# Block-diagonal gate products of an RG-LRU layer on TensorE: from zero-padded 128x128 weights to 64x64 head blocks, with a half swap by DMA

**Profile.** The page is one execution under the profiler, slowest core; times in us unless marked ns, Lnnn a source line. Parts: engine busy times, 40 slices in busy tenths (PEclk is TensorE's granted clock), DMA queues, the critical chain, the costliest instruction groups (busy, mean ns, idle before and its releaser), DMA issues.

```text
span 618.1 us, 8533 instructions; the slowest of 8 cores (610.8 to 618.1 us)
## 1 busy us (share of the span) xinstructions
PE 556.6 (90%) x3118; PEld 493.7 (80%) x3118; DVE 478.9 (77%) x908; ACT 320.5 (52%) x522; POOL 312.3 (51%) x202
## 2 busy tenths in 40 slices
PE   5689999999997998888697589999999999999992
PEld 3259789968997898786576289999999999999981
DVE  0542799999978899999982748878767677677876
ACT  2132665249787987698710724444444444444441
POOL 0025689915853224124014177676665766657465
PEclk7568999979998999899699879999999999999996
DMA  8979995112331343342946025454454444444421
GB/s 239 327 240 298 332 286 204 71 53 87 104 138 34 104 154 153 105 170 68 311 137 248 0 65 175 137 162 145 137 161 137 137 146 136 154 130 140 126 100 68
DMA packets 23482, 94.53 MB, mean 153 GB/s; under 512 B 2704, under 2 KB 2832, under 8 KB 21136
## 3 DMA queue, kind: packets, MB, share of 16 engines
q1 hardware_dynamic: 22432, 90.31, 44.6%
q10 hardware_dynamic: 1008, 3.67, 1.9%
HBM read 92.92 MB, written 1.05 MB: 152 GB/s over the span
## 4 chain that ended last, share of the span: by engine, by line
PE 59%; DVE 23%; ACT 7%; DMA 4%; issue 3%; POOL 2%; SPq 1%; POOLq 0%; DVEq 0%; ACTq 0%
PE ps L559 40%; PE ps L783 8%; PE ps L734 5%; DVE work L1236 4%; DMA work<-w_ada 4%; DVE work L1572 4%; DVE work L1279 3%; DVE work L1269 3%; PE ps L684 3%; DVE work L1265 2%; ACT work L909 2%; ACT work L902 1%; PE ps L613 1%; DVE work L1258 1%; ACT work L1055 1%
## 5 line engine op out<-in xcount | busy, mean ns | idle before, releaser
L1647 POOL TENSOR_TENSOR ring<-work,ring 128x1024 fp32r<-128x1024 f32 x82 | 196.7, 2411 | 204.1 <-ACT ring L839 137.4
L559 PE MATMUL ps<-x,ring 128*128 128x384 f32 (+1 forms) x1344 | 248.4, 344 | 7.7 <-DVE x L1521 4.3
L559 PEld LDWEIGHTS ps<-x,ring 128*128 128x128 f32 x1344 | 241.9, 192 | 15.6 <-issue 9.8
L1572 DVE SCALAR_TENSOR_TENSOR work<-ps,work 128x252 f32<-128x252 f32 (+1 forms) x352 | 167.2, 480 | 57.1 <-ACT work L1082 46.9
L559 PE MATMUL ps<-x,keep 128*128 128x260 f32 (+2 forms) x864 | 116.4, 295 | 7.8 <-DVE work L1236 7.0
L559 PEld LDWEIGHTS ps<-x,keep 128*128 128x128 f32 x864 | 113.2, 194 | 9.9 <-issue 8.9
L839 ACT ACTIVATE ring<-work 128x1024 fp32r<-128x1024 f32 x82 | 86.1, 1054 | 37.0 <-DMA work<-w_mix 15.5
L1668 POOL TENSOR_SCALAR work<-work,mod 128x260 f32<-128x260 f32 x64 | 50.5, 803 | 58.2 <-DMA work<-x_slot 58.2
L1082 ACT ACTIVATE work<-ps,work 128x256 f32<-128x256 f32 x44 | 24.9, 565 | 69.0 <-PE ps L559 69.0
L1223 DVE SCALAR_TENSOR_TENSOR work<-ps,pars,work 128x384 f32<-128x384 f32 x100 | 55.2, 608 | 0.8
L684 PE MATMUL ps<-work 128*128 128x256 f32 (+2 forms) x176 | 47.8, 425 | 6.9 <-DVE work L1236 5.6
(11 more groups left out here) (173 smaller groups left out, 536.8 us busy)
## 6 DMA issues: line engine op xcount, KB each, us to landing
work<-w_up SPq DMA_DIRECT2D x44, 512.0 KB, 4.2
work<-w_ada SPq DMA_DIRECT2D x32, 512.0 KB, 8.9
work<-w_mix SPq DMA_DIRECT2D x24, 512.0 KB, 7.8
work<-w_down SPq DMA_DIRECT2D x22, 512.0 KB, 4.2
work<-x_slot SPq DMA_DIRECT2D x8, 1040.0 KB, 5.7
work<-w_ada SPq DMA_DIRECT2D x8, 1024.0 KB, 20.1
work<-gate ACTq DMA_DIRECT2D x7, 512.0 KB, 4.0
work<-rows SPq DMA_DIRECT2D x2, 1024.0 KB, 7.2
```

The lines of the kernel that those rows point to most:

```text
L559: mm = pe.matmul(dst, w[:, a, k * P:(k + 1) * P], x[:, b, k, lo:lo + n], start=k == 0 and i == 0, stop=k == KT - 1 and i == 2)
L1572: v.scalar_tensor_tensor(out=part, in0=z_of(p, s)[:, dr:dr + OWN // GRID_W, at:at + w], scalar=tap_w[:, p, s, k:k + 1], in1=part, op0=ALU. ...
L1647: g.tensor_tensor(hi[:, 1], land[LAND_OF[i]], hi[:, 0].bitcast(F32), ALU.subtract)\
```

**Timings so far.**

| | us |
|---|---|
| time, median of 2 runs | 621.08 (619.13 and 623.04) |
| profiled execution's own time | 619.94 |
| its span, slowest core | 618.1 (cores 610.8 to 618.1) |
| PE busy (matmul) | 556.6 (90%) |
| VectorE busy | 478.9 (77%) |
| ScalarE busy | 320.5 (52%) |
| GpSimd busy | 312.3 (51%) |
| gate matmuls, line 684: PE busy | 47.8, 176 instructions |
| gate tanhs, line 889: ACT busy | 36.4, 88 instructions |
| share of the gate matmuls in the chain that ended last | 3% |

**Task.**

```python
def _block_diag(x, w, b):
    """Block-diagonal linear map. x (B, T, H*Dh), w (H, Dh, Dh), b (H*Dh,)."""
    bsz, t, _ = x.shape
    nh, dh, _ = w.shape
    y = jnp.einsum("bthi,hij->bthj", x.reshape(bsz, t, nh, dh), w)
    return y.reshape(bsz, t, nh * dh) + b

def _rglru(xc, wa, ba, wx, bx, lam, h0, reverse):
    f32 = jnp.float32
    xf = xc.astype(f32)
    r = jax.nn.sigmoid(_block_diag(xf, wa.astype(f32), ba.astype(f32)))
    i = jax.nn.sigmoid(_block_diag(xf, wx.astype(f32), bx.astype(f32)))
    log_a = -RG_C * r * jax.nn.softplus(-lam.astype(f32))
    a = jnp.exp(log_a)
    u = jnp.sqrt(-jnp.expm1(2.0 * log_a)) * (i * xf)
    return _linear_scan(a, u, h0, reverse)
```

**Modification.** The weights keep only the 64x64 blocks. A group's gate is now two products of 64x64 (head 0 on partitions 0 to 63, head 1 on 64 to 127). The a gate's product goes to the partitions of its own head; the x gate's goes to those of the other head, so that one group's four products take the four quadrants of the array. In the window the halves of neighbouring groups are interleaved over more PSUM banks, with a semaphore between the two heads of one group; in the other units group g's head 0 is paired with group g+2's head 1. The x gate's tanh thus comes out with its 64-partition halves exchanged. ACT writes it to a staging area (for the window, the buffer that later holds the root) and issues two DMA copies that put each half in its place; `gated_x` on VectorE, the next `gates_out`, and in the window `decay_tanh`, wait for them. ACT takes x gate and a gate of a group in turn, in the window too, where all a gates of a unit used to come first; `edge_gates` of the window waits for all 8 tanhs of the unit instead of 4. The number of tanhs and their shapes are the same.

```diff
@@ -136,8 +136,10 @@
 A_CONV = A_UP + GT * WCOLS
 A_GELU = A_CONV + GT * WIN
 A_GW = A_GELU + GT * WIN
-GW_N = GT * 2 * P
-A_ADA = A_GW + 2 * GW_N
+HEAD = P // 2
+GW_N = GT * 2 * HEAD
+A_STAGE = A_GW + 2 * GW_N
+A_ADA = A_STAGE + GT * SLOT
 A_ROW = A_ADA + 2 * D
 A_LAND = A_ROW + D
 WORK_N = A_LAND + N_LAND_MID * D
@@ -238,10 +240,11 @@
         width = [WIN, TC] + LEN
         xr = [area(A_ADA, GT, WIN)] + [area(A_XR + (q - 1) % 2 * GT * SLOT, GT, width[q]) for q in range(1, NB)]
         xr[SLOT0 + 1] = area(A_LAND + D, GT, SLOT)
-        gw = [area(A_GW + i * GW_N, GT, 2, P) for i in range(2)]
+        gw = [area(A_GW + i * GW_N, GT, 2, HEAD) for i in range(2)]
         gw_of = [d if d < 2 else (d - 2) % 2 for d in UNIT_PAR]
         gw_nth = [1 if d < 2 else 2 + (d - 2) // 2 for d in UNIT_PAR]

+        gate_mms = [GT * u for u in range(NU + 1)]
         un_a, un_u, un_i = [], [], []
         for u in range(NU):
             w = width[UNIT_BLOCK[u]]
@@ -254,6 +257,7 @@
                 un_a.append(a_)
                 un_u.append(u_)
                 un_i.append(i_)
+        turned_i = [un_u[u] if u < 2 else area(A_STAGE, GT, width[UNIT_BLOCK[u]]) for u in range(NU)]
         upad = area(A_UP, GT, WCOLS)
         conv = area(A_CONV, GT, WIN)
         gelu_rg = area(A_GELU, GT, WIN)
@@ -268,7 +272,7 @@
         h_win = [area(A_T + d * T_N, GT, WIN) for d in range(2)]
         conv_sq = area(A_UP, GT, WIN)
         conv_r0, conv_r = area(A_UP, WIN), area(A_UP + WIN, WIN)
-        g1_row, gate_bias = area(A_GW, D), area(A_GW + D, D)
+        g1_row, gate_bias = area(A_STAGE, D), area(A_GW, D)
         x_tile = area(A_X, 3, D)
         x1_own = area(A_X1, 2, D)
         ln_rows = area(A_LN, 2, D)
@@ -311,6 +315,8 @@
         conv_tap, side_tap, side_sum, tap0, tap = (sem(n) for n in ("conv_tap", "side_tap", "side_sum", "tap0", "tap"))
         gate_mm, gate_out, edge_off, decayed, rooted = (sem(n) for n in ("gate_mm", "gate_out", "edge_off", "decayed",
                                                                          "rooted"))
+        head_mm = sem("head_mm")
+        swap_in = [sem(f"swap_in{i}") for i in range(2)]
         input_done, factor, scan, unit_done = sem("input_done"), sem("factor"), sem("scan"), sem("unit_done")
         state_step = sem("state_step")
         cmean_mm, csub, csquare, cvar_mm, cvar_out, cstd, crecip, cnewton, cnorm, csilu, conv_hi, conv_lo = (
@@ -333,6 +339,12 @@

         CG_BANK, U_BANK, ROW_BANK, RG_BANK, RX_BANK = 4, (5, 6, 7, 3), 0, (4, 2, 4, 2), (0, 1, 2, 4)

+        GATE_BANKS = [((0, 1), (2, 4), (6, 5))[i] for i in (0, 1, 2, 0, 1, 2, 1, 2)]
+
+        def swapped(u):
+
+            return swap_in[u % 2], 32 * (u // 2 + 1)
+
         def rx_bank(q, g):

             return RX_BANK[g] if q == WINDOW else g
@@ -412,6 +424,7 @@

         OUT_AT = SLOT0 + 2
         FIRST_CONV = CONV_AHEAD + 2 * (MAIN_K + 1 - CONV_AHEAD)
+        CONV_1 = CONV_AHEAD + 2 * (MAIN_K + 1 - CONV_AHEAD) + CONV_AHEAD
         SIDES_USED = 2 * (MAIN_K + 1) + 2 * (MAIN_K // 2) + 2
         WARM_UP = 11
         WIN_AT = (1, 2)
@@ -513,7 +526,7 @@
             g2 = ADA_COLS + KT
             weights(AT[(W_OUT2, 2)])
             weights(AT[(W_OUT2, 3)])
-            s.wait_ge(gate_mm, 8 * NU)
+            s.wait_ge(gate_mm, gate_mms[NU])
             s.dma_start(gate_bias, rows1[:, 0, :]).then_inc(bias1_in, 16)
             ada(g2 + 3)
             s.dma_start(x_tile, x_tok.rearrange("a p d -> p a d")).then_inc(tok_in, 16)
@@ -654,7 +667,7 @@
                 for g in groups:
                     pe.wait_ge(tap, 12 * (q - 1) + TAPPED[g])
                     if q == CONTEXT:
-                        pe.wait_ge(gate_out, 8 * 2)
+                        pe.wait_ge(gate_out, 2 * (3 + 1) if g < 2 else 2 * (6 + 1))
                         if g in U_BANK:
                             pe.wait_ge(conv_tap, GT * (MAIN_K + 1))
                     columns(ps[:, g, 0:width[q] + RG_K], (W_RX, g), x_split[q], 0, width[q] + RG_K).then_inc(rx_mm, 1)
@@ -666,22 +679,50 @@
                     pe.wait_ge(csub, 1)
                 elif q == SLOT0 + 3:
                     pe.wait_ge(cvar_out, 1)
-                if u > 1:
-                    pe.wait_ge(gate_out, 8 * u)
+                pe.wait_ge(gate_out, 8 * u)
                 if u == 2:
                     pe.wait_ge(conv_tap, GT * (MAIN_K + 1))
                     pe.wait_ge(row_sums, 1)
-                for n in range(8):
-                    pe.wait_ge(tap, 12 * q + TAPPED[n % 4 if q == WINDOW else n // 2])
-                    if q == WINDOW:
-                        i, g = n // 4, n % 4
-                        dst = ps[:, RX_BANK[g], 0:w]
-                        if u == 1 or n >= 4:
-                            pe.wait_ge(gate_out, 8 * u + n - 3)
+                for at in range(GT):
+                    if at >= 2:
+                        pe.wait_ge(gate_mm, gate_mms[u] + at - 1)
+                    for h, g in ((0, at), (1, (at + 2) % GT)):
+                        pe.wait_ge(tap, 12 * q + TAPPED[g])
+                        mm = head_gates(u, h, g, ps[:, 4 + g, 0:w], ps[:, 4 + g, SLOT:SLOT + w])
+                    mm.then_inc(gate_mm, 1)
+
+            def head_gates(u, h, g, a_to, i_to):
+
+                one, other = (slice(i * HEAD, (i + 1) * HEAD) for i in (h, 1 - h))
+                w, x = gw[gw_of[u]], xr[UNIT_BLOCK[u]]
+                pe.matmul(a_to[one], w[one, g, 0, :], x[one, g, :], start=True, stop=True)
+                return pe.matmul(i_to[other], w[one, g, 1, :], x[one, g, :], start=True, stop=True)
+
+            def window_gates():
+
+                def half_gates(m, h):
+                    u, g = m // GT, m % GT
+                    a_to, i_to = (ps[:, bank, 0:WIN] for bank in GATE_BANKS[m])
+                    if h == 0:
+                        pe.wait_ge(gw_in[gw_of[u]], 16 * gw_nth[u])
+                        before = [n for n in range(m) if GATE_BANKS[n] == GATE_BANKS[m]]
+                        if before:
+                            pe.wait_ge(gate_out, 2 * (before[-1] + 1))
+                        else:
+                            pe.wait_ge(tap, 6 if m == 0 else 12)
+                            if U_BANK[1] in GATE_BANKS[m]:
+                                pe.wait_ge(conv_tap, CONV_1)
+                            if U_BANK[0] in GATE_BANKS[m]:
+                                pe.wait_ge(row_sums, 1)
                     else:
-                        g, i = n // 2, n % 2
-                        dst = ps[:, 4 + g, i * SLOT:i * SLOT + w]
-                    pe.matmul(dst, gw[gw_of[u]][:, g, i, :], xr[q][:, g, :], start=True, stop=True).then_inc(gate_mm, 1)
+                        pe.wait_ge(head_mm, m + 1)
+                    head_gates(u, h, g, a_to, i_to).then_inc(gate_mm if h else head_mm, 1)
+
+                half_gates(0, 0)
+                for m in range(1, 2 * GT):
+                    half_gates(m - 1, 1)
+                    half_gates(m, 0)
+                half_gates(2 * GT - 1, 1)

             def over_channels(bank, src, done):

@@ -698,8 +739,7 @@
                 mm.then_inc(row_spread, 1)

             all_groups, early, late = range(GT), range(GT // 2), range(GT // 2, GT)
-            for u in UNITS_OF[WINDOW]:
-                gates(u)
+            window_gates()
             recurrent_inputs(CONTEXT, all_groups)
             recurrent_inputs(SLOT0, early)
             gates(2)
@@ -882,12 +922,23 @@
                     a.wait_ge(factor, 2 * 2)
                 elif u >= 4:
                     a.wait_ge(unit_done, u - 3)
-                for n in range(8):
-                    i, g = (n // 4, n % 4) if q == WINDOW else (n % 2, n // 2)
-                    bank, at = (RX_BANK[g], 0) if q == WINDOW else (4 + g, i * SLOT)
-                    a.wait_ge(gate_mm, 8 * u + (n + 1 if q == WINDOW else 2 * g + 2))
-                    a.activation((un_a[u], un_i[u])[i][:, g, :], ps[:, bank, at:at + w], ACT.Tanh, scale=0.5,
-                                 bias=half_bias[:, UNIT_PAR[u] * GT + g, i:i + 1]).then_inc(gate_out, 1)
+                if u > 2:
+                    a.wait_ge(*swapped(u - 1))
+                c = UNIT_PAR[u] * GT
+                for n, g in enumerate(range(GT) if q == WINDOW else (0, 2, 1, 3)):
+                    if q == WINDOW:
+                        a_from, i_from = (ps[:, bank, 0:w] for bank in GATE_BANKS[GT * u + g])
+                        a.wait_ge(gate_mm, gate_mms[u] + g + 1)
+                    else:
+                        a_from, i_from = ps[:, 4 + g, 0:w], ps[:, 4 + g, SLOT:SLOT + w]
+                        a.wait_ge(gate_mm, gate_mms[u] + n // 2 + 3)
+                    a.activation(turned_i[u][:, g, :], i_from, ACT.Tanh, scale=0.5,
+                                 bias=half_bias[:, c + g, 1:2]).then_inc(gate_out, 1)
+                    a.activation(un_a[u][:, g, :], a_from, ACT.Tanh, scale=0.5,
```

(30 more changed lines are left out.)

**Outcome.** New time over old: 1.0302, so slower.

The changed kernel took 641.5 us (median) against 621.44 us for the kernel before on the same chip: a ratio of 1.0302, 95% interval 1.0257 to 1.0346. It is 3% slower, where about no change had been forecast.

A forecast was written before the change was run, and what follows sets the result against it. VectorE was taken as the bound nearly throughout 128 to 298 us, working 16.8 of a block's 17 us. The sum 621.1 - 1 + 1 gave near 621, lowered to 620.5 us for the context's earlier start; range 616 to 626.

The forecast's parts named there:

- small tiles overlap and so halve TensorE's time: Gate products: 64x64 tiles run side by side, so twice the instructions should need about half the time.
- The feared other side, tiles that don't overlap: Window's gates take 13.65 us more and blocks' PE work outgrows VectorE's period: about 645 us; slower in all 0.06.
- in the blocks the paired order ends where the old one did: Units outside the window: the paired order starts only when all taps are there and ends where it did.
- VectorE's edge work on the first window unit waits about 1 us longer: Window: VectorE's edge work on the first unit waits for 8 tanhs instead of 4, about 1 us longer.
- the window's tanhs end 1 us earlier: Window: tanhs set the pace once the products are shorter, and end about 1 us earlier; 1 us counted as gained.
- a pace of 0.62 us a tanh: Window: 16 tanhs at about 0.62 us, plus the start and the wait for the last taps.
- ScalarE's drain and the two issues cost 0.4 us a unit and 1 us in all: Each unit: ScalarE drains and issues the copies, an estimated 0.4 us a unit, about 1 us back in all.
- The three or four units on the path: Of the units in which ScalarE drains and issues copies, three or four lie on the path: about 1 us.
- 10 us of slack and the output projection hide the landing: Copies of 3 to 5 us hide in a block's 10 us slack; in the last unit under 19.26 us of projection.

**Why the prediction was wrong.**

It was forecast that the change would end within a microsecond of the kernel before; it came out 3% slower. The main cause of the measured outcome has two halves of nearly the same size, and neither is the tiles. With full products and no copies, the new order of the gates alone took the kernel from 620.5 to 628.5 us (8 us); with tiles in place, adding the copies took it from 627.0 to 635.0 us (8.0 us). The tiles between the two took 1.6 us off, which is hardly more than the runs can tell. Together that is 14.4 us, near the 14.8 us of the changed kernel's second measurement (635.0 against 620.2); what the first (641.5 us) has beyond it is at the end of this section. The order was taken apart with full products only, and what its parts cost under tiles wasn't measured.

**That small tiles overlap and so halve TensorE's time: right.** In a block's unit, at a clock of 1.00, the 32 tile instructions take 1.96 us from the first start to the last end (core 0 of the changed kernel; the third line is the first tanh):

```profile
160.77 0.43 PE L698 MATMUL ps<-work 64*64 64x256 f32 x1
...
162.35 0.38 PE L699 MATMUL ps<-work 64*64 64x256 f32 x1
...
163.70 0.47 ACT L935 ACTIVATE work<-ps,half_bias 128x256 f32<-128x256 f32 x1
```

against 3.62 us for the 16 full instructions of a unit before. That fits what the Trainium skill's TensorEngine Tiling (Array Packing), under Key Properties, says, that different tiles can load weights and multiply in parallel. Its section PSUM Bottleneck adds that copying PSUM out may then become the bottleneck. In that unit of the blocks the trace agrees: 1.96 us of products were followed by eight tanhs 0.36 us apart. In the window it doesn't: on the slowest core, at a clock of 0.50, ScalarE still waited 0.51 to 0.85 us for TensorE before six of the eight pairs of tanhs, and longer before the other two. The feared other side, tiles that don't overlap, didn't occur.

**That in the blocks the paired order ends where the old one did: wrong, 5.8 us.** It holds neither for TensorE nor for ScalarE. Before, half of the products ran under the second half of VectorE's taps, and the first tanh came 0.35 us after the second half began. With group g paired with group g+2, no group has all its products until the third pair, and TensorE stands idle for 3 us until the last taps. With full products it then ended 4.7 us after the last tap at one block, against 1.7 us before (slowest core of each), and the first tanh came 5.1 us after the products could start. On that core TensorE's clock had fallen to the lower level just after the idle time; on the four cores where the same products took 3.3 us instead of 5.0 the tanh came after 3.8 us, and in the changed kernel, whose tiles shorten the products, about 3.9 us on core 0 at the same block, for most of it at the lower clock. ScalarE then delivers the first taps of later blocks late: VectorE waited 5.2 to 6.9 us for them over all blocks, by core, against 2.0 us before. With the old order put back in the blocks alone the kernel took 622.7 us instead of 628.5 (6.3 us by the ratios), and that wait was 2.0 us again. The step counted where the last product ends and forgot where the first one is needed. The prediction also took VectorE for the bound by its 16.82 us of work in a stretch of 17.00 us; ScalarE was busy for 16.87 us of the same stretch, though for only 12.2 to 14.5 us of each of the four before it.

**That VectorE's edge work on the first window unit waits about 1 us longer, and the window's tanhs end 1 us earlier: mis-sized, and the gain didn't come.** The edge work waited 3.45 us on the slowest core of the changed kernel, and 3.0 to 5.1 us by core with full products in the new order. ScalarE now alternates x gate and a gate, so the unit's a gates are complete only when nearly all 8 tanhs are. VectorE had no gap in this stretch before; with only the window in the new order the kernel is still at 622.7 us against 620.2 (ratio 1.0030, interval 1.0014 to 1.0046), 2 to 2.5 us. The gain was counted from a pace of 0.62 us a tanh. But each step of TensorE had to wait for the one before (1.31 us idle each), so that ScalarE got two tanhs in about 1.7 us, and on the slowest core the clock was 0.50, 1.2 GHz, for all of the gates, where full products had brought it back to 1.00 partway. Tiles in the window alone cost 1.4 us over full products by the ratios (1.0155 and 1.0132), within the noise of the two intervals; in the blocks alone they gained 3.0 (625.5 against 628.5).

**That ScalarE's drain and the two issues cost 0.4 us a unit and 1 us in all: mis-sized, 5.2 us.** The 0.4 us had no measurement behind it; the kernel before shows 0.33 us for each issue of a weight load. The gap measured behind the tanhs of the units outside the window was mostly about 1.5 us (up to 2.4): the two issues keep the queue 1.1 us, the weights' issue another 0.6, and all of it behind a wait for the last x tanh, so that ScalarE soon stands empty. With copies of only 64 elements a partition, which VectorE didn't wait for, the kernel took 632.1 us against 627.0 without any (4.4 us by the ratios), and VectorE's wait for first taps in the blocks rose from between 4.1 and 5.7 us to between 8.2 and 9.5, by core. The three or four units on the path may have been right: at 1.5 us they come to an estimated 4.5 to 6 us.

**That 10 us of slack and the output projection hide the landing: half right, 2.9 us.** In the blocks the slack held but for a microsecond or two: VectorE waited 0.6 to 1.9 us at one block, and up to 2.4 at another. In the last unit it waited 5.8 to 8.9 us on all eight cores. On the slowest core the copies landed there after 8.5 us and not 3 to 5; x and four tiles of modulation weights had been issued in the 6 us before, which is the likely reason, though no run moved them. The output projection did hide much of it: VectorE's later wait for it fell from between 8.2 and 9.6 us with the tiny copies to between 2.9 and 4.8 with the real ones. But the chain didn't go through it: it went from the copy through the last scans to the ConvFFN's weights, whose landing buffer comes free behind them. Real copies in place of tiny ones took the time from 632.1 to 635.0 us (3.7 us by the ratios).

**The clock of 0.81.** This was not in the prediction at all. The first measurement gave 3.0%, the second, beside the experiments, 2.4% (634.99 us, ratio 1.0237, 1.0208 to 1.0266). The profile of the first had six cores at 0.81 between about 212 and 350 us, that of the second none; in the first, 48 input instructions on core 1 took 6.69 to 6.94 us in that stretch, and 6.11 to 6.21 in the kernel before. The spans of its eight cores go the same way, 622.4 and 627.5 us on the two cores at 1.00 and 628.9 to 638.4 on the six at 0.81; but the cores of the second profile, with no 0.81, span 625.4 to 634.3. In every execution of the first measurement two cores or more had a mean clock of 0.89 or less, in the four of the second none was below 0.899. The Trainium skill's TensorE: Matmul & The Clock Gate, in Part 1: The HAM clock gate, describes a peak-current limit that holds a die at 13/16 of 2.4 GHz, 1.95 GHz, which is 0.81. The level agrees; that the whole die is held does not, as cores 2 and 3 ran at 1.00 beside cores 0 and 1. That the difference between the two measurements (4 us by the ratios, whose intervals just overlap) is this clock was only argued: no run isolated it, and whether the chip, the moment or something in the kernel sets it off stays open.

**What to carry to other kernels.**

Before reordering products to suit the array, ask when the consumer needs the first result, not when the last is done: an order that completes nothing until the end takes away an overlap that no busy time shows. A DMA issued from a compute engine costs that engine the drain and the issue, here 1.5 us a time; look for the gap on the issuing engine ("issue" in the waits) before looking at the landing. And a transfer that is small beside its slack has to be timed behind what other queues issue just then.

**What the runs showed of the hardware.**

- Copies from one part of on-chip memory to another, between the halves of the partitions, two at a time and of 192 to 384 KB, landed in 3.2 us at best, 4.9 us in the median and 10.7 us at worst (core 7, second profile of the changed kernel). The last unit's, of 192 KB, took 8.54 us, with x and four weight tiles issued on another queue in the 6 us before.
- One such issue took ScalarE's queue 0.56 us in the median (0.47 to 0.83, first profile, core 1), where the weight load, placed so that it could go under a running tanh, showed 0.33, at 512 KB as at 256. Right behind the two copies' issues the same load of 256 KB showed 0.6 us and more.
- After the clock had fallen to 1.2 GHz, a run of full 128x128 products brought it back within the window's gates, while on the slowest core a run of 64x64 tiles in the same place of the same schedule left it at 0.50 for 16 us. With no copies, the mean over these 16 us was 0.79 to 1.00 by core with full products and 0.50 to 0.85 with tiles.
- After 3 us in which TensorE stood idle, the same 14 full products' instructions took 4.96 to 4.98 us on four cores of one execution, the clock reading 0.53 on the slowest, and 3.29 us on the other four.
- One kernel, two profiled executions on different occasions: six of eight cores at 0.81 in the one, none in the other.
